# A hybrid encoder layer in split fp32: last window of each product handled tile by tile, norm sums moved, and GpSimd's weight remainders of the middle stages in four pieces

### Which function is being tuned?

```
x += 0.5 * (silu(h @ w_gate) * (h @ w_up)) @ w_down        # h = rmsnorm(x); 5632 wide; FFN 1
z  = rmsnorm(x) @ w_in       # SSM input, MLA latents, rope key, memory query, three gates
A  = S5 complex-diagonal SSM(z), GELU, gated GLU           # 64 groups, 64 modes each
B  = latent attention, 16 heads, chunk-causal mask;   C = 4-head attention into 256 memory tokens
x += (sig(gA)*(A@W_A) + sig(gB)*(B@W_B) + sig(gC)*(C@W_C)) @ w_out
x += 0.5 * FFN 2;  final rmsnorm
```

### What does the change do?

What it does, part by part:

- FFN: the last up chunk is multiplied tile by tile (`by_tile`), and each finished tile raises `tile_done`. DVE follows per tile: product in place in PSUM, cast to `phi`, subtract to `plo`. `prod` is gone. Down chunks 0 and 1 wait per operand block (`operand`) and not per chunk.
- Merge: the branch order is ssm, mem, mla; the last branch's last chunk and the split of `merged` go tile by tile in the same way; in the tail the `out` windows begin in half 0, and FFN 2's `next_h` follows that.
- Norm sums of FFN 1, mix and FFN 2 move to the start of the next window, which does its chunk 0 in two pairs of tiles; only the second pair waits for `mean_ready`.
- `s5_constants` is cut: from the second `square` on it is `s5_turns`, run after the head's product. `powers(1)` and `phases(0)` move behind the scaling of w=0.
- `split_w` issues four instructions for each chunk from `CH_Z` up to `CH_MERGE` (112 chunks).

```diff
         def split_w(e, c, size, i=None, per=0):
             wait(e, w_hi, c + 1, i, per)
-            e.tensor_tensor(wlo[:, c % SPL, 0:size], raw[:, c % RAW, 0:size],
-                            whi[:, c % SPL, 0:size].bitcast(F32), ALU.subtract).then_inc(w_lo, 1)
+            n = 4 if CH_Z <= c < CH_MERGE else 1
+            for r in range(n):
+                s = slice(r * size // n, (r + 1) * size // n)
+                ins = e.tensor_tensor(wlo[:, c % SPL, s], raw[:, c % RAW, s], whi[:, c % SPL, s].bitcast(F32), ALU.subtract)
+            ins.then_inc(w_lo, 1)
...
+            if by_tile:
+                order = [(q, m) for m in range(tiles) for q in range(n)]
+            elif second_pair:
+                order = [(q, m) for r in range(2) for q in range(n) for m in range(2 * r, 2 * r + 2)]
+            else:
+                order = [(q, m) for q in range(n) for m in range(tiles)]
+            for q, m in order:
+                if second_pair and (q, m) == (0, 2):
+                    second_pair()
+                if operand and m == 0:
+                    operand(q)
...
+                if by_tile and q == n - 1 and m < tiles - 1:
+                    ins.then_inc(tile_done, 1)
...
-        BR = [("ssm", 4, 2, D), ("mla", 8, 2, D + SSM_W), ("mem", 4, 1, D + SSM_W + HEADS * HD)]
+        BR = [("ssm", 4, 2, D), ("mem", 4, 1, D + SSM_W + HEADS * HD), ("mla", 8, 2, D + SSM_W)]
...
-                        window("out", 0, 2, 2 * w, 1 - w % 2)
+                        window("out", 0, 2, 2 * w, w % 2 if step == "tail" else 1 - w % 2)
...
                             if step == "head" and kind == "up" and k == 0:
                                 e.wait_ge(half_free[1], gr[1])
-                                e.wait_ge(mean_ready, 2 * NORM[name] + 1)
+                                sums(name, 7)
+                                pair = lambda: e.wait_ge(mean_ready, 2 * NORM[name] + 1)
...
                         if w == 1 and k == 0:
-                            e.wait_ge(mean_ready, 2 * NORM["mix"] + 1)
+                            sums("mix", 7)
+                            pair = lambda: e.wait_ge(mean_ready, 2 * NORM["mix"] + 1)
...
                             for m in range(4):
-                                ins = e.tensor_tensor(prod[:, m], banks[:, 4 + m, 0:N], silu_g[:, m], ALU.mult)
...
+                                if m < 3:
+                                    wait(e, tile_done, done + m + 1, i, 3)
...
+                                o = banks[:, 4 + m, 0:N]
+                                e.tensor_tensor(o, o, silu_g[:, m], ALU.mult).then_inc(prod_set, 1)
+                                wait(e, prod_set, 4 * at + m + 1, i, 4)
+                                e.tensor_copy(phi[:, m], o).then_inc(prod_hi, 1)
+                                wait(e, prod_hi, 4 * at + m + 1, i, 4)
+                                ins = e.tensor_tensor(plo[:, m], o, phi[:, m].bitcast(F32), ALU.subtract)
...
+                            if c == CH_FFN1 + 15:
+                                s5_turns()
...
                 powers(0)
-                powers(1)
-                phases(0)
                 mean_inv("mix", D, bank=7)
...
+                    if w == 0:
+                        powers(1)
+                        phases(0)
...
+                            o = banks[:, 4 + m, 0:N]
+                            e.tensor_tensor(o, o, gate[:, m], ALU.mult).then_inc(merged_set, 1)
+                            wait(e, merged_set, sets + 2 * m + 1, i, 8)
+                            e.tensor_tensor(o, o, merged[:, m], ALU.add).then_inc(merged_set, 1)
+                            wait(e, merged_set, sets + 2 * m + 2, i, 8)
+                            link(e.tensor_copy(mhi[:, m], o))
+                            ins = e.tensor_tensor(mlo[:, m], o, mhi[:, m].bitcast(F32), ALU.subtract)
```

More of the change, by code:

```diff
@@ L400, in three, with products @@
             return e.matmul(out, lo_s, hi_m, start=False, stop=stop)
-        def products(e, c, half, n, width, tiles, ahi, alo, k, first, last, cols=N, i=None, per=0):
+        def products(e, c, half, n, width, tiles, ahi, alo, k, first, last, cols=N, i=None, per=0, by_tile=False,
+                     second_pair=None, operand=None):
             wait(e, w_lo, c + 1, i, per)
@@ L407, in products @@
             wl = wlo[:, s, 0:n * width].rearrange("p (t c) -> p t c", t=n)
[L408 to L412, removed]
+            if by_tile:
[9 more added lines that the diff above has]
+                    operand(q)
+                a, b = wh[:, q, m * P:(m + 1) * P], wl[:, q, m * P:(m + 1) * P]
+                ins = three(e, banks[:, 4 * half + m, 0:cols], a, b, ahi[:, k + q, 0:cols], alo[:, k + q, 0:cols],
+                            first and q == 0, last and q == n - 1)
+                if by_tile and q == n - 1 and m < tiles - 1:
+                    ins.then_inc(tile_done, 1)
             ins.then_inc(w_used, 1)
@@ L1116, in visit @@
                                     e.wait_ge(half_free[half], gr[half] + 3 * (FFN_BLOCKS - 1) + 1 + w // 2)
-                            products(e, c, half, 2, WIN, 4, phi, plo, 2 * (k % 2), k % 2 == 0, k % 2 == 1, N, i, per)
+                            products(e, c, half, 2, WIN, 4, phi, plo, 2 * (k % 2), k % 2 == 0, k % 2 == 1, N, i, per,
+                                     operand=operand if k < 2 else None)
                     ffn_stream(e, c0, visit)
@@ L1565, in visit @@
[L1565 to L1571 removed]
+                                if m < 3:
+                                    wait(e, tile_done, done + m + 1, i, 3)
+                                else:
+                                    wait(e, w_used, c + 1, i, per)
@@ L1945, in merge_dve @@
-                        ins.then_inc(half_free[1], 1)
-                        if b < 2:
-                            wait(e, half_free[1], g[1] + before + 1, i, 5)
-                        else:
-                            for r, t in enumerate(two):
-                                if r == 1:
-                                    wait(e, half_free[1], g[1] + before + 1, i, 5)
-                                link(e.tensor_copy(mhi[:, t], merged[:, t]))
-                                e.tensor_tensor(mlo[:, t], merged[:, t], mhi[:, t].bitcast(F32),
-                                                ALU.subtract).then_inc(m_split, 1)
-                            wait(e, m_split, 4 if i is not None else 2, i, 2)
+                            ins = e.tensor_tensor(merged[:], merged[:], banks[:, 4:8, 0:N], ALU.add)
@@ new lines, in merge_dve @@
+                        ins.then_inc(half_free[1], 1)
+                        wait(e, half_free[1], g[1] + before + 1, i, 5)
+                    if kind == "branch" and k == BR[b][1] - 1 and b == 2:
+                        wait(e, gate_ready, (3 if step == "body" else 0) + b + 1, i, 3)
+                        done = TD_MERGE + (3 if step == "body" else 0)
+                        sets = 8 if step == "body" else 0
+                        for m in range(4):
+                            if m < 3:
+                                wait(e, tile_done, done + m + 1, i, 3)
+                            else:
+                                wait(e, w_used, c + 1, i, 48)
+                            o = banks[:, 4 + m, 0:N]
+                            e.tensor_tensor(o, o, gate[:, m], ALU.mult).then_inc(merged_set, 1)
[4 more added lines that the diff above has]
+                            ins = e.tensor_tensor(mlo[:, m], o, mhi[:, m].bitcast(F32), ALU.subtract)
+                            if m < 3:
+                                ins.then_inc(m_split, 1)
+                            else:
+                                ins.then_inc(half_free[1], 1)
+                                wait(e, half_free[1], g[1] + before + 1, i, 5)
```

92 lines of the change are left out of this document (44 added, 48 removed).

### What does the profiler show before the change?

The page is one execution under the profiler, slowest core; times in us unless marked ns, Lnnn a source line. Parts: engine busy times, 40 slices in busy tenths (PEclk is TensorE's granted clock), DMA queues, the critical chain, the costliest instruction groups (busy, mean ns, idle before and its releaser), DMA issues.

```text
span 3239.5 us, 51544 instructions
## 1 busy us (share of the span) xinstructions
PE 3085.8 (95%) x20534; PEld 3050.3 (94%) x20534; DVE 1190.1 (37%) x1944; ACT 1088.1 (34%) x1369; POOL 2037.8 (63%) x876
## 2 busy tenths in 40 slices
PE   7999999999999889699999999998999999999997
PEld 7999999999999889688899999998999999999996
DVE  8832222222226698756623121212522222222223
ACT  5323333333334344323433333332433333333332
POOL 7656666666666344444476766666666666666663
PEclk9999999999999889899999999999999999999998
DMA  6544544444445232223244544444444444444542
GB/s 216 165 124 149 149 149 149 149 149 149 149 149 156 77 103 68 70 70 96 85 150 144 156 142 147 149 146 132 145 150 149 150 148 150 149 149 149 149 149 98
DMA packets 237692, 442.86 MB, mean 137 GB/s; under 512 B 14161, under 2 KB 33169, under 8 KB 237585
## 3 DMA queue, kind: packets, MB, share of 16 engines
q1 hardware_dynamic: 237584, 441.34, 44.9%
HBM read 436.81 MB, written 4.47 MB: 136 GB/s over the span
## 4 chain that ended last, share of the span: by engine, by line
PE 75%; DVE 11%; POOL 7%; issue 6%; ACT 1%; DMA 0%; POOLq 0%; SPq 0%; DVEq 0%; ACTq 0%
PE banks L398 24%; PE banks L399 23%; PE banks L400 23%; POOL wlo L393 7%; DVE hlo L1394 2%; PE banks L1200 1%; DVE hf L1407 1%; DVE elh L1415 1%; DVE s5v L1415 0%; PE banks L1224 0%; DVE mla_p L1745 0%; PE banks L1166 0%; DVE xs L1671 0%; PE banks L453 0%; PE banks L455 0%
## 5 line engine op out<-in xcount | busy, mean ns | idle before, releaser
L393 POOL TENSOR_TENSOR wlo<-raw,whi 128x1024 fp32r<-128x1024 f32 (+4 forms) x848 | 2006.1, 2369 | 1140.1 <-ACT whi L388 1139.8
L388 ACT ACTIVATE whi<-raw 128x1024 fp32r<-128x1024 f32 (+4 forms) x848 | 868.5, 1027 | 1850.3 <-PE banks L400 1728.7
L398 PE MATMUL banks<-hhi,whi 128*128 128x320 f32 (+1 forms) x4016 | 1253.8, 312 | 51.5 <-issue 14.0
L399 PE MATMUL banks<-hlo,whi 128*128 128x320 f32 (+1 forms) x4016 | 1248.3, 311 | 0.0
L400 PE MATMUL banks<-hhi,wlo 128*128 128x320 f32 (+1 forms) x4016 | 1248.2, 311 | 0.0
L398 PEld LDWEIGHTS banks<-hhi,whi 128*128 128x128 f32 x4016 | 763.9, 190 | 54.9 <-issue 33.5
L399 PEld LDWEIGHTS banks<-hlo,whi 128*128 128x128 f32 x4016 | 763.6, 190 | 0.4 <-issue 0.2
L400 PEld LDWEIGHTS banks<-hhi,wlo 128*128 128x128 f32 x4016 | 762.7, 190 | 0.0
L398 PE MATMUL banks<-phi,whi 128*128 128x320 f32 x1408 | 437.8, 311 | 19.9 <-DVE plo L1575 19.9
L399 PE MATMUL banks<-plo,whi 128*128 128x320 f32 x1408 | 437.4, 311 | 0.0
L400 PE MATMUL banks<-phi,wlo 128*128 128x320 f32 x1408 | 437.3, 311 | 0.0
(11 more groups left out here) (280 smaller groups left out, 2918.3 us busy)
## 6 DMA issues: line engine op xcount, KB each, us to landing
raw<-i_ffn_w_gate SPq DMA_DIRECT2D x176, 512.0 KB, 3.6
raw<-i_ffn_w_up SPq DMA_DIRECT2D x176, 512.0 KB, 3.7
raw<-i_ffn_w_down SPq DMA_DIRECT2D x176, 512.0 KB, 3.6
raw<-i_w_in SPq DMA_DIRECT2D x136, 512.0 KB, 3.7
raw<-i_w_post SPq DMA_DIRECT2D x80, 512.0 KB, 3.6
raw<-i_w_uq SPq DMA_DIRECT2D x16, 384.0 KB, 3.3
raw<-i_w_mem_k SPq DMA_DIRECT2D x8, 512.0 KB, 4.3
raw<-i_w_mem_v SPq DMA_DIRECT2D x8, 512.0 KB, 4.0
```

The costliest lines, as they stand in the source:

```text
L388: e.activation(whi[:, c % SPL, 0:size], raw[:, slot, 0:size], ACT.Copy).then_inc(w_hi, 1)
L393: e.tensor_tensor(wlo[:, c % SPL, 0:size], raw[:, c % RAW, 0:size], whi[:, c % SPL, 0:size].bitcast(F32), ALU.subtract).then_inc(w_lo, 1)
L398: e.matmul(out, hi_s, hi_m, start=start, stop=False)
L399: e.matmul(out, hi_s, lo_m, start=False, stop=False)
```

### What were the times without the change?

| | |
|---|---|
| median of 3 runs | 3242.78 us (3240.9 to 3247.93) |
| the profiled execution's own time | 3241.28 us |
| its span | 3239.5 us |
| TensorE busy | 3085.8 us (95%) |
| weight loads | 3050.3 us (94%) |
| GpSimd | 2037.8 us (63%) |
| VectorE | 1190.1 us (37%) |
| ScalarE | 1088.1 us (34%) |
| DMA | 442.86 MB, mean 137 GB/s |

### What happened to the run time?

Faster: a run takes 1.6% less time than it did.

The changed kernel takes **3192.8 us** (median of 4 runs, 3192.3 to 3193.5); the kernel before, timed beside it, 3243.9 (3240.9 to 3247.9). The ratio is 0.9842, with a 95% interval of 0.9825 to 0.9859: faster by 51 us. The forecast was 3194, so the time is right. Two of its terms are not: the gain at the start of z was priced twice as high as it came out (9 against 4.3), and that of the S5 stretch at a third (3 against 8.3). The two errors cancel, which is luck.

The account below looks back on a forecast made before the run. TensorE, busy 95%, bounds the kernel; only its some 154 us idle, mostly waiting for DVE, can move. Terms 12.9 + 5 + 9 + 3 + 6.3 + 11.1 + 2.0 - 1 = 48.3 took 3241.3 to 3193.0; forecast median 3194, range 3170 to 3225.

Parts of the forecast that it names:

- FFN tails, 12.9: Ends of both FFNs: tile by tile removes the plo stalls and the low clock behind them, 6.5 plus 6.4 us.
- Head of FFN 1, 5: FFN 1's first pass: the 10.2 us stall moves to down chunk 2 and shrinks to about 9.3; gain 5 (2 to 9).
- Start of z, 9: Start of z: no stall before w=1, part A earlier, less 1.7 for pieces; gain 9 us (4 to 12).
- does the 8.0 moved behind it plus about 5 for two POOL subtractions: Start of z: DVE's time for powers(1) and phases(0) between scaling w=0 and scaling w=1.
- 10.7 earlier: Start of z: part A starts at 1095.5 instead of 1106.24, with a stall of 7.6 in place of 5.7.
- for five chunks: -1.7: Start of z: in pieces a chunk takes POOL 3.9 us, more than TensorE's 3.52, costing 1.7.
- Four pieces in the S5 steps, 3: S5 steps: a small gain of 3 us, between a cost of 18 and a gain of 25 from pieces.
- Attention, 6.3: Attention passes: in pieces three normalisations take about 2.2, not 5.04, removing three 2.1 us stalls; gain 6.3 (0 to 7).
- Merge, 11.1 + 2.0 - 1: Merge: tail stall mostly gone 11.1 (8 to 11.7), FFN 2 starting earlier 2.0, small mem chunks before gate chunks cost 1.
- the slower rival: Middle stages: all POOL time of the pieces is paid, 82 us, giving 3285; decides from 57 us paid; chance 0.04.
- the pieces cost what they add: Rival, S5 steps, attention and z: DVE waits with POOL's longer time or POOL keeps the port; 3224, chance 0.19.
- the pieces help the S5 chain: Rival, S5 steps: DVE's 50 us of waiting halves and TensorE's 22 us of idling go; 3172, chance 0.17.

Follow-up runs that it names:

- e1: The changed kernel with every weight remainder of the middle stages in one instruction again, the rest of the change kept: 3204.6 us (0.9878).
- e3: The changed kernel with the first two windows of z whole (16 chunks) and four pieces from the third window on: 3187.6 us (0.9829).
- e2: The kernel before with only the four pieces of split_w added: 3228.3 us (0.9954).
- e5: The changed kernel with TensorE's old order in the last chunk of up windows and merge, VectorE's chain still by tiles: 3202.4 us (0.9864).
- v4: e3 with the turns' last doubling split around the first addition of FFN 1's tail, and eight pieces in attention: 3185.1 us (0.9825).
- e9_eight: e3 with eight pieces per chunk in place of four: 3185.7 us (0.9814).
- e10: e3 with four pieces also in FFN 1's first pass and the passes around it that share its chunks: 3187.4 us (0.9827).

### Why was the prediction right, step by step?

- **FFN tails, 12.9.** Measured 13.2. The chain of product, cast and subtraction took 1.5 us a tile, and none of its PSUM reads waited for GpSimd, as the older products in the earlier trace rows had shown: all 264 of them in both FFNs took 0.49 to 0.50 us.
- **Head of FFN 1, 5.** Measured 6.3. The stall moved to down chunk 2 and was 8.2, where I had 9.3.
- **Start of z, 9: mis-sized.** Measured 4.3. The step that failed is "does the 8.0 moved behind it plus about 5 for two POOL subtractions", 13 us in all. With whole remainders (e1) `powers(1)` and `phases(0)` took 16.2, from 1056.8 to 1072.9: waits of 8.1 spread over seven instructions, where I had two. In four pieces they took 19.4, from 1058.8 to 1078.2, and 8.3 of that is one instruction shut out for a queue of pieces. Only with whole remainders up to the third window and pieces from there on (e3) did they take the 13.5 that I had. So my "10.7 earlier" was 7.5 in e1, pieces from the third window on added 2.6 (e3), and those in the first two took 5.8 back. The term that I had set against the pieces, "for five chunks: -1.7", looked at TensorE's wait for `wlo` alone; that wait was 1.6 in the changed kernel and 0.9 in e1. The pieces' real cost went by way of VectorE. I had read turn by turn off, where VectorE met whole remainders one at a time, and took it for a rule.
- **Four pieces in the S5 steps, 3: mis-sized.** Measured 8.3, in the shorter of two forms; 4 to 5 in the longer. VectorE's busy time there fell by 7.1 (167.5 before, 160.4 after). Each instruction's time above the shortest of its form, added up, fell from 52 to 43, so VectorE's waits neither stayed nor halved. The step took "a small gain" between -18 and 25 without a reason for its size. One of its premises was wrong: it had scans run beside pieces, but the scans, of which one in 16 overlapped a remainder before, took up to 1.26 and 1.30 beside pieces. The two scans, before and then after (duration in ns, minimum, median, maximum):

```profile
L1675 DVE TENSOR_TENSOR_SCAN v_re<-dec,xs x8: 832/833/833, 1122.4 to 1291.8; 128x324 f32<-128x324 f32 x8
L1676 DVE TENSOR_TENSOR_SCAN v_im<-dec,xs x8: 806/806/808, 1123.2 to 1292.6; 128x324 f32<-128x324 f32 x8
```

```profile
L1708 DVE TENSOR_TENSOR_SCAN v_re<-dec,xs x8: 831/1038/1258, 1106.8 to 1268.7; 128x324 f32<-128x324 f32 x8
L1709 DVE TENSOR_TENSOR_SCAN v_im<-dec,xs x8: 800/844/1303, 1107.6 to 1269.4; 128x324 f32<-128x324 f32 x8
```

- **Attention, 6.3.** Measured 5.6 in the changed kernel, 7.1 in e2. The three stalls of 2.1 are gone. The three normalisations of the first pass, with whole remainders and in pieces (e1, whose row has the 5.04 of the earlier trace rows, then the changed kernel):

```profile
1396.55 5.04 DVE L1779 TENSOR_SCALAR mla_p<-mla_p,stats 128x128 f32<-128x128 f32 x3
```

```profile
1391.68 2.17 DVE L1779 TENSOR_SCALAR mla_p<-mla_p,stats 128x128 f32<-128x128 f32 x3
```

- **Merge, 11.1 + 2.0 - 1.** Measured 10.6. The stall of 9.6 went entirely, so did the 2.0 at FFN 2's entry. The two turns of the merge's loop stall 5.5 together, against 4.4 before; I had left them out. No experiment gives their cause, but the traces hold a strong candidate. At both turns of all 14 kernels a DMA of 16 KB on queue 8, which the page lists as "instruction", starts within 1 us of TensorE's stop. TensorE goes on 2.6 to 3.0 us after that DMA's start in the 26 turns that have one, whatever the stall's length (2.0 to 3.0). The two longest stalls, 3.8 in e5 and 4.3 in v4, are the two turns with two such DMAs; the profile puts these down to GpSimd's `wlo`, but at the turn at 2046.04 of the changed kernel TensorE went on while that remainder still ran (to 2046.62). From 221 to 990 us, inside FFN 1's loop, where TensorE idles at no turn, the queue is silent. Its row from 1877 to 1880.5 in the changed kernel, around the first stall (transfers, MB, share):

```profile
q8 instruction: 1, 0.02, 1.6%
```

The queue also moves 16 KB every 18 us or so elsewhere in the merge, with no stall beside it. So it fits that TensorE waits for code when it jumps back in the long loop, but no run shows it by changing the loop.
- **Outside the sum.** Memory attention and what leads to it gained 2.2, which I had at nothing; the start up to FFN 1 and the head of FFN 2 took 2.1 back.

Had the two z terms come out as priced, the total would be the same within 1 us. One figure of the slower rival does not come out of its own terms: it would have decided from 46 us on (3194 + 3 + 6 + 46 = 3249, 0.2% above 3242.8), not from 57; nothing measured hangs on it. Of the rivals, "the pieces cost what they add" was true in two windows of z, by 5.8, and "the pieces help the S5 chain" true in part of its stretch: the trace held for both a place, and I had made them exclude each other. The port was the disputed point. The Trainium skill (SBUF — State Buffer, Who interferes with whom) says that whoever starts first gets the shared pair for the whole instruction and the other blocks. This case's traces agree with the whole instruction: in the four long waits listed below, VectorE's instruction ended only after the last whole piece beside it. They add that the next in GpSimd's queue can have it again: 15 whole pieces passed beside one VectorE instruction.

### What carries over to other kernels?

Before you cut an engine's long instruction into pieces, look where that engine is behind. While it kept pace here, the pieces let a short instruction of the other engine in sooner; while it caught up, they stood in one queue that could shut the other out for all of them. Which of the two happened hung on what the other engine did next, so try it stage by stage. Where an operand has several tiles, form it tile by tile from PSUM and have TensorE finish the tiles in that order; ask which half the next products write, since that may wait for the last tile. And compare stage by stage: two errors of 5 us hid in a total that was right to 1.

### What did the runs show of the hardware?

- **A queue of short GpSimd instructions can keep the port.** One VectorE instruction of 0.2 to 0.5 us took 8.58, 6.44 and 4.32 beside 15, 14 and 6 whole pieces, in three kernels, and in `v4_eight_attention` 3.72 beside 8, in two passes. The instructions around them mostly took turns, one piece each. Each of these waits ended only when GpSimd's queue had run out, in `e9_eight` for 0.04 us. The first three came first on SBUF operands alone after reads of PSUM; others in that position were let in, so this is not the rule, and what decides stays open.
- **The price of a piece.** 256 columns took 0.74 to 0.77 in the queues beside the two long waits on such pieces, with starts 0.70 apart; 128 columns took 0.45 to 0.50, with starts 0.42 apart. Where the two engines took turns (17 pieces from 1026.63 on), 256 columns took 0.74 to 0.92. In the mean of the middle stages 256 columns took 0.82. The row of its group in the changed kernel, 1011.6 to 1577:

```profile
L398 POOL TENSOR_TENSOR wlo<-raw,whi 128x256 fp32r<-128x256 f32 x248 | 194.0, 818 | 115.8 <-ACT whi L390 115.8
```

- **The same instructions, other lengths.** The stretch up to FFN 1 took 68.9 to 74.9 us, and the S5 stretch in four pieces 195.2 to 200.9, in kernels that mostly differ elsewhere (e3 and e10, equal from FFN 1's first passes on, have 195.7 and 200.2). Where 3 us matter, neither a median of four runs nor one profile is enough alone: read the stage's own length, and in more than one profile.
